# Sixteen more tokens through row gathers in the expert stage of a streaming encoder layer

## The chip, the cores and the metric

The kernel runs on one core of a Trainium2 chip. The metric is the device time of one execution in microseconds, as the median of several runs. Engines are named as in the profile: PE (TensorE matmuls), PEld (its weight loads), DVE (VectorE), ACT (ScalarE), POOL (GpSimd), SP (SyncE, here only a queue of transfers).

## The reference, cut to what matters

One layer with 256 prompt tokens and 64 sample tokens, width 2048: a norm and input projection, differential attention and an S5 state-space mixer, an output projection with residual, and then PEER expert retrieval. Only the last part is touched:

```
q = (xt @ w_peer_q).reshape(T, 8, 2, 128)            # T = 320 tokens
s = einsum('thcd,hcnd->thcn', q, peer_keys)          # top 16 of each half, then top 16 of the sums
eidx, g = ...                                        # 8 heads x 16 experts of 16384, softmax gates
act = gelu(einsum('td,thkd->thk', x, peer_u[eidx]))
out = einsum('thk,thkd->td', g * act, peer_v[eidx])
```

Each token uses 128 experts (8 heads times 16), each of them one row of `peer_u` and one of `peer_v`, 2048 numbers (8 KB) long.

## The kernel before

**Two ways to the same experts.** For the 256 prompt tokens all 16384 experts are computed densely. They are taken in 128 blocks of 128 experts. For each block a *first product* gives the hidden values (128 experts by 256 tokens, contracted over 16 chunks of 128 of the width) and a *second product* adds gated hidden values times `peer_v` into the outputs. For the 64 sample tokens only the chosen rows are read, by *row gathers*: `PICKED` = 64 indirect transfers of `peer_u` rows and 64 of `peer_v` rows. A gather brings 128 rows of 8 KB, one for each partition; partitions 0 to 63 hold one half of the 64 tokens' picks and partitions 64 to 127 the other.

**Precision.** Every float32 operand is split into a high and a low fp32r part. ACT writes the high part of a weight piece (`high_piece`, L534), and DVE (`low`, L951) or, up to the end of the first section's first products, POOL (`low_parts`, L503) writes the low part. A block of weights is 1 MB and has four pieces of 128 by 512; `w_parts` holds four pieces, so piece q of the next block can be converted only after PE has used piece q of this block. The raw blocks come over the SP queue into a ring of four.

**Sections.** The blocks are taken in sections of 48, 48 and 32 (`SECS`): all first products of a section, then all its second products. In section 0 a first product is 48 matmuls of 256 columns (`product`, L1613 to L1615: high by high, high by low, low by high). In sections 1 and 2 it is 16 pairs, one matmul of 512 columns with both token parts side by side and one of 256 (L1978, L1979). A second product is 24 matmuls of 512 columns (L1999 to L2001). `both_of(dc)` is the place of chunk dc of the tokens, 512 words: 256 high, 256 low.

**The order on each engine is written out by hand.** In a *first-product block* b of sections 1 and 2 it is:

```
DVE: low q0, folded(b-2), low q1, low q2, [gathered], [evacuate, b<=6], low q3
ACT: high q0 of b+1, gelu(b-1), high q1, q2, q3 of b+1, low_half_out(b)
```

`folded` adds the two psum halves of a hidden block, `gelu` waits for it, and `low_half_out` copies a half out of PSUM. In a *second-product block* k it is:

```
DVE: low q0, weighted(k+1), low q1, hidden_low(k), low q2, [gathered], low q3
ACT: hidden_high(k+1), [gates_in], high q0 to q3 of the next block
```

`weighted` multiplies the hidden block with its gates and `hidden_high`, `hidden_low` split it. The gates of eight expert blocks (one *chunk*) are read back from a scratch tensor by `gates_in`, 1 MB each, into one of two buffers `gstream`.

**Gates.** They are made in section 0, blocks 25 to 37: DVE builds one-hot matrices for 8 tokens at a time, PE multiplies them (`spread_gates`, L1953, a batch of 4 tokens, 64 batches), ACT copies them and writes them out. DVE picks the sample tokens' experts after that (`picks_of(2)`); at block `SAMPLE_IDS` = 46 ACT issues four small transfers that put indices and gates into gather layout.

**Gathers.** `gather_at` gives each gather a block: the n-th of `peer_u` goes to slot 6 + 88n//64, where slots 0 to 47 are the second products of section 0 and 48 to 95 the first products of section 1. The `peer_v` gathers have the same slots over section 1's second products, section 2's first products (48 to 79) and its second products (80 on). `gathered(g)` (L1541 for `peer_u`, a product with a sum along the row; L1546 for `peer_v`, a multiply and add) runs on DVE between low q2 and low q3 of its block. POOL issues a gather as soon as DVE has used the one three before it.

**After a section** `evacuate` adds the eight PSUM banks to `acc` on DVE: two in block 0 of the next first products and one in each of blocks 1 to 6.

Of the kernel before, what the change touches and what calls it, by code (L numbers as in the profile page):

```python
# [7 lines left out]
F32 = mybir.dt.float32  # L8
# [8 lines left out]
P = 128  # L17
# [51 lines left out]
def gate_batches(block):  # L69

    blocks, total = GATE_LAST - GATE_FIRST + 1, TP // 4
    return [m for m in range(total) if GATE_FIRST + m * blocks // total == block]


def gather_at(section, product, k):
# [8 lines left out]
    return [PICKED * late + n for n in range(PICKED) if 6 + n * 88 // PICKED == slot]  # L84


def build(nc, io):
# [8 lines left out]
    with ctx:  # L96
# [130 lines left out]
        H = ex(0, max(SECS) * TP).rearrange("p (i t) -> p i t", i=max(SECS))  # L227
        gstream = [ex(12288 + GI * TP * i, GI * TP) for i in range(2)]
# [9 lines left out]
        eid_f, eid = ex(28872, PICKS), ex(29000, PICKS, U32)  # L238
        ids = ex(29128, PICKED, U32)
        gs_, dots, coef = (ex(29192 + PICKED * i, PICKED) for i in range(3))  # L240
# [211 lines left out]
        def _(pool):  # L452
# [42 lines left out]
            pool.memset(ones2, 1.0).then_inc(S["ones"], 1)  # L495

# [11 lines left out]
            pool.wait_ge(S["sid"], 64)  # L508
            pool.wait_ge(S["x_sv"], 16)
            pool.dma_start(acc, io["x_tmp"][:, :, 0:TP]).then_inc(S["acc_in"], 16)  # L510
            pool.wait_ge(S["xs_sv"], 16)
            for half in range(2):
                pool.dma_start(xs[64 * half:64 * half + 64, :], io["xs_tmp"]).then_inc(S["xs_in"], 16)
            pool.wait_ge(S["gs_mm"], TP // 4)
            for g in range(2 * PICKED):
                b, k = g % 3, g % PICKED
                if g >= 3:
                    pool.wait_ge(S["row_used"], g - 2)
                table = io["peer_u_rows"] if g < PICKED else io["peer_v"].rearrange("k p n -> (k p) n")
# [4 lines left out]
        def _(act):  # L524
# [277 lines left out]
            def normed_high(i):  # L802

                act.wait_ge(S["w_used"], 4 * (B_PQ + 12 + i) + 4)
                for dc in PQ_ORDER[4 * i:4 * i + 4]:
                    act.wait_ge(S["xn2"], dc + 1)
                    act.activation(both_of(dc)[:, 0:TP], xn2T[:, dc, 0:TP], ACT.Copy).then_inc(S["x2_hi"], 1)
# [28 lines left out]
            def gelu(s, k):  # L836

                if s == 0:
                    act.wait_ge(S["w_used"], 4 * (a_block(s) + k + 1))
                    act.activation(H[:, k, :], bank(k % 2, TP), ACT.Gelu_apprx_tanh).then_inc(S["h_g"], 1)  # L840
# [4 lines left out]
            def low_half_out(s, k):  # L845
                act.wait_ge(S["w_used"], 4 * (a_block(s) + k + 1))
                act.activation(H[:, k, :], psum[:, k % 2, TP:COLS], ACT.Copy).then_inc(S["h_c"], 1)

            def hidden_high(s, k):
# [5 lines left out]
                act.activation(h_parts[:, k % 2, 0, :], H[:, k, :], ACT.Copy).then_inc(S["h_hi"], 1)  # L855
# [14 lines left out]
            def gates_in(c):  # L870
# [3 lines left out]
                act.dma_start(gstream[c % 2], io["g_tmp"][c].rearrange("p b x -> p (b x)")).then_inc(S[f"gm{c % 2}"], 16)  # L874

            act.wait_ge(S["x_sv"], 16)
            for s in range(SECTIONS):
# [3 lines left out]
                for b in range(n):  # L881
# [16 lines left out]
                    if s == 0 and 1 <= b <= 4:  # L898
                        act.wait_ge(S["xs_tr"], b)
                        act.activation(xs_rows[0:T_SAMPLE, 512 * (b - 1):512 * b], psum[0:T_SAMPLE, 2 + b % 2, :], ACT.Copy).then_inc(S["xs_rows"], 1)  # L900
                    if s == 0 and b == 5:
                        act.wait_ge(S["xs_rows"], 4)
                        act.dma_start(io["xs_tmp"], xs_rows[0:T_SAMPLE, :]).then_inc(S["xs_sv"], 16)
# [5 lines left out]
                    if s == 0:  # L909
                        if b == GATE_LAST + 2:  # L910
                            act.wait_ge(S["gw0"], 16 * (GTB // 2))
                            act.wait_ge(S["gw1"], 16 * (GTB // 2))
                            gates_in(0)
                            gates_in(1)
                        if b == SAMPLE_IDS:
                            act.wait_ge(S["eid"], 1)
                            act.wait_ge(S["picks"], NT)
                            for half in range(2):
                                to, of = slice(64 * half, 64 * half + 64), slice(PICKED * half, PICKED * (half + 1))
                                act.dma_start(ids[to, :], eid[0:T_SAMPLE, of]).then_inc(S["sid"], 16)  # L920
                                act.dma_start(gs_[to, :], gate[0:T_SAMPLE, 2, of]).then_inc(S["sid"], 16)
# [3 lines left out]
                for k in range(n):  # L925
# [7 lines left out]
                    if s == 1 and k == 1:  # L933
                        act.wait_ge(S["row_used"], PICKED)
                        act.activation(coef, dots, ACT.Gelu_apprx_tanh).then_inc(S["gelu_s"], 1)
                    if s == 2 and k == 21:
                        act.wait_ge(S["row_used"], 2 * PICKED)
# [9 lines left out]
        def _(dve):  # L947
# [460 lines left out]
            def normed_low(i):  # L1408
                for k in range(4 * i, 4 * i + 4):
                    dc = PQ_ORDER[k]  # L1410
                    dve.wait_ge(S["x2_hi"], k + 1)
                    tt(both_of(dc)[:, TP:], xn2T[:, dc, 0:TP], both_of(dc)[:, 0:TP].bitcast(F32), ALU.subtract).then_inc(S["x2_lo"], 1)
# [77 lines left out]
            for e in range(TP // 8):  # L1490
# [12 lines left out]
            chain(dve.scalar_tensor_tensor(eid_f[0:T_SAMPLE, :], pick_i[0:T_SAMPLE, 2, :], float(PK), pick_j[0:T_SAMPLE, 2, :], ALU.mult, ALU.add))  # L1503
            dve.tensor_copy(eid[0:T_SAMPLE, :], eid_f[0:T_SAMPLE, :]).then_inc(S["eid"], 1)
# [8 lines left out]
            def weighted(s, k):  # L1513
# [3 lines left out]
                h = H[:, k, :].rearrange("p (b t) -> p b t", t=GT)  # L1517
                if g % GI == 0:
                    dve.wait_ge(S[f"gm{c % 2}"], 16 * (c // 2 + 1))
                dve.wait_ge(S["h_g"], g + 1)  # L1520
                gate_k = gstream[c % 2].rearrange("p (b i t) -> p b i t", i=GI, t=GT)[:, :, g % GI, :]
                tt(h, h, gate_k, ALU.mult).then_inc(S["e_w"], 1)

            def folded(s, k):

                dve.wait_ge(S["h_c"], SEC_AT[s] - SEC_AT[1] + k + 1)
                tt(H[:, k, :], bank(k % 2, TP), H[:, k, :], ALU.add).then_inc(S["h_f"], 1)

            def hidden_low(s, k):

                dve.wait_ge(S["h_hi"], SEC_AT[s] + k + 1)
                tt(h_parts[:, k % 2, 1, :], H[:, k, :], h_parts[:, k % 2, 0, :].bitcast(F32), ALU.subtract).then_inc(S["h_lo"], 1)

            def gathered(g):

                row, k = rows[g % 3], g % PICKED
                dve.wait_ge(S[f"gr{g % 3}"], 16 * (g // 3 + 1))
                if g == 0:
                    dve.wait_ge(S["xs_in"], 32)
                if g < PICKED:  # L1540
# [590 lines left out]
```

## Time and profile before

| | |
|---|---|
| median of 3 runs | 2260.94 us (2259.35 to 2263.97) |
| profiled execution | 2260.43 us, span 2258.4 us |
| busy share of the span | PE 96%, DVE 75%, ACT 50%, POOL 25% |
| transfers | 540.68 MB, mean 239 GB/s |
| TensorE clock granted | 0.99 |
| section 0, first products | 731 to 1091 us |
| section 0, second products | 1091 to 1360 us |
| section 1, first and second products | 1360 to 1630, 1630 to 1891 us |
| section 2, first and second products | 1891 to 2076, 2076 to 2254 us |

Times inside the span count from its start. The busy shares are averages over stages with different limits, so the stages are read one by one. Matmuls overlap, so the pace of PE is read from the distance between starts and not from their durations.

### The profile page before, as it was taken

To read this page: it belongs to the slowest core of one execution; us is meant where nothing else is said; L and a number is where in the kernel's file an instruction comes from. 1 tells how busy PE (TensorE), PEld (TensorE's weight loads), DVE (VectorE), ACT (ScalarE), POOL (GpSimd) and SP (SyncE) were. 2 spreads that over 40 slices of the span, in tenths; PEclk is the share of its full clock that TensorE was granted. 3 is DMA by queue.
4 is the path that set the end of the run, shared out by engine and by line. 5 is a ranking of instruction groups with operands and counts; after the bars stand their busy time and mean duration, and the time that the engine had idled before them with its cause. 6 is when DMAs were issued, how large, how long until landed. Compare 5 with 4: busy or idle time off the path is not lost.

```text
span 2258.4 us, 34739 instructions
## 1 busy us (share of the span) xinstructions
PE 2173.6 (96%) x12707; PEld 1904.0 (84%) x12707; DVE 1700.1 (75%) x2971; ACT 1123.7 (50%) x2106; POOL 573.7 (25%) x437
## 2 busy tenths in 40 slices
PE   8799899899999989999999999999999999999998
PEld 7685787779899989999888888888888888888887
DVE  6947874665566982888398888878778888878966
ACT  5233445654544544554455554555555554555554
POOL 1002420000276897558311111111101111112100
PEclk9999999899999999999999999999999999999999
DMA  7542237223443544776788997888778998787864
GB/s 299 117 117 76 82 108 242 82 75 127 170 152 132 172 154 168 224 235 220 276 338 351 369 361 301 324 323 338 286 293 346 364 354 331 306 329 307 344 221 160
DMA packets 127253, 540.68 MB, mean 239 GB/s; under 512 B 27728, under 2 KB 62080, under 8 KB 66144
## 3 DMA queue, kind: packets, MB, share of 16 engines
q1 hardware_dynamic: 62608, 361.76, 44.8%
q0 software_dynamic: 19888, 139.85, 15.0%
q10 hardware_dynamic: 44640, 37.56, 5.4%
q8 instruction: 67, 1.10, 0.2%
q14 instruction: 50, 0.41, 0.1%
HBM read 510.17 MB, written 28.38 MB: 238 GB/s over the span
## 4 chain that ended last, share of the span: by engine, by line
PE 53%; issue 20%; POOL 12%; DVE 11%; ACT 2%; DMA 1%; ACTq 0%; POOLq 0%; SPq 0%; DVEq 0%
POOL w_parts L503 12%; PE psum L1999 10%; PE psum L1978 10%; PE psum L2001 10%; PE psum L2000 10%; PE psum L1979 5%; DVE experts L951 5%; DVE w_parts L951 3%; ACT w_parts L534 1%; PE psum L1637 1%; DVE experts L1546 1%; PE psum L1639 1%; PE psum L1638 1%; DMA ring<-in_w_in 1%; DVE experts L1541 1%
## 5 line engine op out<-in xcount | busy, mean ns | idle before, releaser
L534 ACT ACTIVATE w_parts<-ring 128x512 fp32r<-128x512 f32 x1296 | 805.5, 630 | 817.9 <-PE psum L2001 339.7
L951 DVE TENSOR_TENSOR w_parts<-ring,w_parts 128x512 fp32r<-128x512 f32 x1040 | 700.6, 691 | 395.3 <-ACT w_parts L534 389.9
L1978 PE MATMUL psum<-x_parts,w_parts 128*128 128x512 f32 x1280 | 449.8, 396 | 3.1 <-DVE w_parts L951 1.2
L1613 PE MATMUL psum<-x_parts,w_parts 128*128 128x256 f32 (+1 forms) x1344 | 411.8, 306 | 24.6 <-POOL w_parts L503 13.6
L503 POOL TENSOR_TENSOR w_parts<-ring,w_parts 128x512 fp32r<-128x512 f32 x256 | 361.1, 1423 | 196.7 <-ACT w_parts L534 191.2
L1999 PE MATMUL psum<-w_parts,h_parts 128*128 128x512 f32 x1024 | 399.0, 390 | 4.5 <-DVE h_parts L951 2.7
L2001 PE MATMUL psum<-w_parts,h_parts 128*128 128x512 f32 x1024 | 398.4, 389 | 0.0
L2000 PE MATMUL psum<-w_parts,h_parts 128*128 128x512 f32 x1024 | 398.4, 389 | 0.0
L1615 PE MATMUL psum<-x_parts,w_parts 128*128 128x256 f32 (+1 forms) x1344 | 397.2, 296 | 0.0
L1614 PE MATMUL psum<-x_parts,w_parts 128*128 128x256 f32 (+1 forms) x1344 | 397.1, 295 | 0.0
L1979 PE MATMUL psum<-x_parts,w_parts 128*128 128x256 f32 x1280 | 358.8, 280 | 0.0
L1978 PEld LDWEIGHTS psum<-x_parts,w_parts 128*128 128x128 f32 x1280 | 239.8, 187 | 63.0 <-DVE w_parts L951 7.0
L1613 PEld LDWEIGHTS psum<-x_parts,w_parts 128*128 128x128 f32 x1344 | 257.3, 191 | 33.5 <-POOL w_parts L503 16.6
L1614 PEld LDWEIGHTS psum<-x_parts,w_parts 128*128 128x128 f32 x1344 | 257.9, 192 | 0.7
L1615 PEld LDWEIGHTS psum<-x_parts,w_parts 128*128 128x128 f32 x1344 | 257.2, 191 | 0.0
L1979 PEld LDWEIGHTS psum<-x_parts,w_parts 128*128 128x128 f32 x1280 | 241.9, 189 | 0.0
L1999 PEld LDWEIGHTS psum<-w_parts,h_parts 128*128 128x128 f32 x1024 | 192.2, 188 | 45.9 <-DVE w_parts L951 3.1
L2001 PEld LDWEIGHTS psum<-w_parts,h_parts 128*128 128x128 f32 x1024 | 192.2, 188 | 40.1
L2000 PEld LDWEIGHTS psum<-w_parts,h_parts 128*128 128x128 f32 x1024 | 192.2, 188 | 39.7
L951 DVE TENSOR_TENSOR experts<-experts 128x256 f32<-128x256 f32 (+10 forms) x329 | 192.0, 595 | 7.2 <-ACT experts L667 2.9
L520 POOL DMA_INDIRECT experts<-in_peer_v,experts x64 | 76.8, 1199 | 458.3 <-DVE experts L1546 376.6
L520 POOL DMA_INDIRECT experts<-in_peer_u_rows,experts x64 | 73.4, 1146 | 421.8 <-DVE experts L1541 420.9
(237 smaller groups left out, 2521.8 us busy)
## 6 DMA issues: line engine op xcount, KB each, us to landing
ring<-in_peer_u SPq DMA_DIRECT2D x128, 1024.0 KB, 4.8
ring<-in_peer_v SPq DMA_DIRECT2D x128, 1024.0 KB, 5.1
ring<-in_w_in SPq DMA_DIRECT2D x31, 1024.0 KB, 4.9
ring<-in_w_out SPq DMA_DIRECT2D x16, 1024.0 KB, 4.8
ring<-in_w_pq SPq DMA_DIRECT2D x16, 1024.0 KB, 4.8
g_tmp<-experts ACTq DMA_DIRECT2D x16, 1024.0 KB, 6.1
experts<-g_tmp ACTq DMA_DIRECT2D x16, 1024.0 KB, 8.0
experts<-in_xT SPq DMA_DIRECT2D x7, 640.0 KB, 10.0
```

What stands on the lines that cost most here:

```text
L503: pool.tensor_tensor(w_parts[:, q, 1, :], ring[:, k, 512 * q:512 * (q + 1)], w_parts[:, q, 0, :].bitcast(F32), ALU.subtract).then_inc(S["w ...
L520: pool.indirect_dma_start(rows[b], None, table, bass.IndirectOffsetOnAxis(ap=ids[:, k:k + 1], axis=0)).then_inc(S[f"gr{b}"], 16)
L534: act.activation(w_parts[:, q, 0, :], ring[:, b % SLOTS, 512 * q:512 * (q + 1)], ACT.Copy).then_inc(S["w_hi"], 1)
L951: return dve.tensor_tensor(out, a, b, op)
L1613: pe.matmul(out, w_parts[:, q, 0, c], moving(0), start=start, stop=False)
L1614: pe.matmul(out, w_parts[:, q, 0, c], moving(1), start=False, stop=False)
L1615: return pe.matmul(out, w_parts[:, q, 1, c], moving(0), start=False, stop=stop)
L1978: pe.matmul(bank(b % 2), w_parts[:, q, 0, 128 * d:128 * d + 128], both_of(dc), start=dc == 0, stop=False)
L1979: ins = pe.matmul(bank(b % 2, TP), w_parts[:, q, 1, 128 * d:128 * d + 128], both_of(dc)[:, 0:TP], start=False, stop=dc == DC - 1)
L1999: pe.matmul(out, high, w_parts[:, q, 0, :], start=first, stop=False)
L2000: pe.matmul(out, high, w_parts[:, q, 1, :], start=False, stop=False)
L2001: ins = pe.matmul(out, low, w_parts[:, q, 0, :], start=False, stop=last)
```

## The change

- The last 16 prompt tokens (`XT`; `TD` = 240 are left) leave the dense part and go through row gathers too. Their 128 experts are laid over 8 groups of 16 partitions (`XPARTS`), so they need 16 more gathers (`EXTRA`) of each table: `GATHERS` = 80 instead of 64 per table, in slots 6 + 88n//80, the extra ones first. DVE does 80 + 80 `gathered` instead of 64 + 64.
- The first products take 240 columns instead of 256, and 480 instead of 512. The second products keep their matmuls; the stationary columns of the 16 tokens are zero. The gates have 60 batches instead of 64 (`GTB` = 15), and hidden operations on ACT and DVE have 240 columns.
- The 16 tokens' outputs are in 128 partial rows in `extra_rows`. A new `extra_outputs` adds them into PSUM with a 0/1 matrix `fold`: four float32 matmuls of 512 columns in section 2 after its first four second products.
- Space: one `gstream` buffer is left for odd chunks. Gates of even chunks go into 256-word gaps between the token parts (`spaces`): two transfers instead of one, and `weighted` takes two operations there (224 and 16 columns).
- ACT issues more transfers in section 0: at block 39 one more for the gates and 8 for `extra_rows`; at block 46 twenty small ones instead of four. POOL's queue has one more (`fold`) ahead of the gathers. DVE has two more small operations for the indices.

The core of the diff:

```diff
+XT = 16
+TD = T_PROMPT - XT
+XPARTS = P // XT
-GTB = TP // GT
+GTB = TD // GT
+GATHERS = PICKED + PICKS // XPARTS
+EXTRA = PICKS // XPARTS
-    return [PICKED * late + n for n in range(PICKED) if 6 + n * 88 // PICKED == slot]
+    return [GATHERS * late + n for n in range(GATHERS) if 6 + n * 88 // GATHERS == slot]
-            return x_flat[:, word:word + 2 * TP]
+            return x_flat[:, word:word + 2 * TD]
+        spaces = x_flat.bitcast(F32).rearrange("p (a c) -> p a c", a=8)[:, :, 1024:1280]
 # ACT, gates_in
-                act.dma_start(gstream[c % 2], io["g_tmp"][c].rearrange("p b x -> p (b x)")).then_inc(S[f"gm{c % 2}"], 16)
+                if c % 2:
+                    act.dma_start(gstream, io["g_tmp"][c].rearrange("p b x -> p (b x)")).then_inc(S["gm1"], 16)
+                else:
+                    act.dma_start(spaces[:, 0:7, :], io["g_tmp"][c][:, 0:14, :].rearrange("p (a b) x -> p a (b x)", b=2)).then_inc(S["gm0"], 16)
+                    act.dma_start(spaces[:, 7, 0:GI * GT], io["g_tmp"][c][:, 14, :]).then_inc(S["gm0"], 16)
 # ACT, block 39 (GATE_LAST + 2)
                             gates_in(0)
                             gates_in(1)
+                            act.wait_ge(S["xs_sv"], 16)
+                            for part in range(XPARTS):
+                                act.dma_start(extra_rows[XT * part:XT * part + XT, :], io["xs_tmp"][0:XT, :]).then_inc(S["xr"], 16)
 # ACT, block 46 (SAMPLE_IDS), after the four transfers of the sample tokens
+                            for part in range(XPARTS):
+                                to, of = slice(XT * part, XT * part + XT), slice(EXTRA * part, EXTRA * (part + 1))
+                                act.dma_start(ids[to, 0:EXTRA], eid[P - XT:P, of]).then_inc(S["sid"], 16)
+                                act.dma_start(gs_[to, 0:EXTRA], gate[P - XT:P, 1, of]).then_inc(S["sid"], 16)
 # DVE, weighted
-                tt(h, h, gate_k, ALU.mult).then_inc(S["e_w"], 1)
+                if c % 2:
+                    tt(h, h, gstream.rearrange("p (b i t) -> p b i t", i=GI, t=GT)[:, :, i, :], ALU.mult).then_inc(S["e_w"], 1)
+                else:
+                    first = h[:, 0:14, :].rearrange("p (a b) t -> p a b t", b=2)
+                    tt(first, first, spaces[:, 0:7, :].rearrange("p a (b i t) -> p a b i t", i=GI, t=GT)[:, :, :, i, :], ALU.mult)
+                    tt(h[:, 14, :], h[:, 14, :], spaces[:, 7, GT * i:GT * (i + 1)], ALU.mult).then_inc(S["e_w"], 1)
 # PE, first products of sections 1 and 2
-                            pe.matmul(bank(b % 2), w_parts[:, q, 0, 128 * d:128 * d + 128], both_of(dc), start=dc == 0, stop=False)
-                            ins = pe.matmul(bank(b % 2, TP), w_parts[:, q, 1, 128 * d:128 * d + 128], both_of(dc)[:, 0:TP],
+                            pe.matmul(bank(b % 2, 2 * TD), w_parts[:, q, 0, 128 * d:128 * d + 128], both_of(dc), start=dc == 0, stop=False)
+                            ins = pe.matmul(bank(b % 2, TD), w_parts[:, q, 1, 128 * d:128 * d + 128], both_of(dc)[:, 0:TD],
                                             start=False, stop=dc == DC - 1)
+            def extra_outputs():
+                pe.wait_ge(S["acc_in"], 32)
+                pe.wait_ge(S["row_used"], GATHERS + EXTRA)
+                for q in range(4):
+                    pe.matmul(bank((2 * q + 3) % 8), fold, extra_rows[:, COLS * q:COLS * (q + 1)], start=False, stop=False)
```

## Rows read from the trace of the kernel before

**Rows 1.** Windows by stage: us, busy PE, PEld, DVE, ACT, POOL, clock, DMA share, GB/s.

```profile
731.00:1091.00 360.00, 342.53 (x2858) 339.81 (x2856) 264.99 (x483) 185.66 (x328) 271.14 (x189) 1.00 0.59 195
...
1360.00:1630.00 270.00, 268.64 (x1536) 234.70 (x1536) 216.10 (x315) 142.29 (x288) 38.11 (x33) 1.00 0.83 321
...
1891.00:2076.00 185.00, 183.16 (x1027) 156.96 (x1025) 149.05 (x192) 95.00 (x192) 26.45 (x23) 1.00 0.82 319
```

**Rows 2.** Timeline of PE: start, duration, instruction.

```profile
850.31 0.28 PE L1613 MATMUL psum<-x_parts,w_parts 128*128 128x256 f32 x1
...
860.39 0.28 PE L1613 MATMUL psum<-x_parts,w_parts 128*128 128x256 f32 x1
...
948.69 1.95 PE L1953 MATMUL psum<-experts 128*128 128x128 f32 x16
950.39 0.36 PE L1613 MATMUL psum<-x_parts,w_parts 128*128 128x256 f32 x1
```

**Rows 3.** Timeline of ACT in section 0's second products.

```profile
1159.13 0.40 ACT L855 ACTIVATE h_parts<-experts 128x256 fp32r<-128x256 f32 x1
...
1164.57 0.40 ACT L855 ACTIVATE h_parts<-experts 128x256 fp32r<-128x256 f32 x1
```

**Rows 4.** Timeline of POOL: the freest run, then windows where DVE picks experts.

```profile
1076.30 10.60 POOL L503 TENSOR_TENSOR w_parts<-ring,w_parts 128x512 fp32r<-128x512 f32 x8 [0.18 <-ACT w_parts L534]
...
785.00:805.00 20.00, 15.55 (x123) 14.95 (x124) 19.76 (x24) 6.31 (x12) 20.00 (x12) 1.00 0.34 114
```

**Rows 5.** Timeline of ACT at blocks 39 and 46, PE after it.

```profile
1039.73 0.92 ACTq L874 DMA_DIRECT2D experts<-g_tmp  x2
...
1084.95 0.50 ACTq L920 DMA_DIRECT2D experts<-experts  x1
...
1088.23 0.42 ACT L855 ACTIVATE h_parts<-experts 128x256 fp32r<-128x256 f32 x1 [2.44 <-issue]
...
1090.65 0.63 ACT L534 ACTIVATE w_parts<-ring 128x512 fp32r<-128x512 f32 x1 [0.43 <-PE psum L1615]
...
1091.27 0.47 PE L1999 MATMUL psum<-w_parts,h_parts 128*128 128x512 f32 x1 [0.66 <-issue]
```

**Rows 6.** Timeline of the SP queue: one of three like constants in a row.

```profile
29.00 0.43 SPq L371 DMA_DIRECT2D small<-in_dmask  x1
```

**Rows 7.** Timeline of DVE and ACT in a first-product block with a gather.

```profile
1501.52 1.29 DVE L951 TENSOR_TENSOR w_parts<-ring,w_parts 128x512 fp32r<-128x512 f32 x2 [1.00 <-ACT w_parts L534]
...
1506.14 0.42 DVE L951 TENSOR_TENSOR experts<-psum,experts 128x256 f32<-128x256 f32 x1
1507.57 1.29 DVE L951 TENSOR_TENSOR w_parts<-ring,w_parts 128x512 fp32r<-128x512 f32 x2 [1.00 <-ACT w_parts L534]
...
1506.60 0.42 ACT L843 ACTIVATE experts<-experts 128x256 f32<-128x256 f32 x1 [2.18 <-DVE experts L951]
```

**Rows 8.** Timeline of DVE: gathers with an evacuation, then those of `peer_v`.

```profile
1371.87 2.28 DVE L1541 SCALAR_TENSOR_TENSOR experts<-experts 128x2048 f32<-128x2048 f32 x1
...
1378.52 2.28 DVE L1541 SCALAR_TENSOR_TENSOR experts<-experts 128x2048 f32<-128x2048 f32 x1
...
1997.04 2.34 DVE L1546 SCALAR_TENSOR_TENSOR experts<-experts 128x2048 f32<-128x2048 f32 x1
2003.14 2.35 DVE L1546 SCALAR_TENSOR_TENSOR experts<-experts 128x2048 f32<-128x2048 f32 x1
...
2077.75 2.35 DVE L1546 SCALAR_TENSOR_TENSOR experts<-experts 128x2048 f32<-128x2048 f32 x1
...
2083.09 2.35 DVE L1546 SCALAR_TENSOR_TENSOR experts<-experts 128x2048 f32<-128x2048 f32 x1
```

**Rows 9.** Windows with transfers in section 0's second products.

```profile
1133.00:1355.00 222.00, 222.00 (x981) 183.83 (x980) 197.91 (x306) 115.89 (x204) 34.64 (x30) 1.00 0.91 357
1149.32:1154.76 5.44, 5.44 (x25) 4.50 (x24) 4.36 (x6) 2.84 (x6) 0.00 (x0) 1.00 1.00 367
...
1209.16:1214.60 5.44, 5.44 (x25) 4.50 (x24) 4.36 (x6) 2.84 (x6) 0.00 (x0) 1.00 1.02 428
```

More of the change, by code:

```diff
@@ L225, in ex @@
             return r if dt == F32 else r.bitcast(dt)
-        H = ex(0, max(SECS) * TP).rearrange("p (i t) -> p i t", i=max(SECS))
-        gstream = [ex(12288 + GI * TP * i, GI * TP) for i in range(2)]
+        H = ex(0, max(SECS) * TD).rearrange("p (i t) -> p i t", i=max(SECS))
+        gstream = ex(14336, GI * TD)
+        extra_rows = ex(12288, D)
+        fold = ex(11520, P)
         acc = ex(16384, DC * TP).rearrange("p (a b) -> p a b", a=DC)
@@ L237, in build @@
         gT, iT, jT = (ex(28104 + TP * i, TP) for i in range(3))
-        eid_f, eid = ex(28872, PICKS), ex(29000, PICKS, U32)
-        ids = ex(29128, PICKED, U32)
-        gs_, dots, coef = (ex(29192 + PICKED * i, PICKED) for i in range(3))
+        eid_f, eid = ex(11648, PICKS), ex(11776, PICKS, U32)
+        ids = ex(28872, GATHERS, U32)
+        gs_, dots, coef = (ex(28872 + GATHERS * (i + 1), GATHERS) for i in range(3))
         def a_block(s):
@@ L1489, in _ @@
             eqA = psum[:, 5:7, :].rearrange("p b (t j) -> p (b t) j", t=4)
-            for e in range(TP // 8):
+            for e in range(TD // 8):
                 eight = slice(8 * e, 8 * e + 8)
@@ L1534, in gathered @@
             def gathered(g):
-                row, k = rows[g % 3], g % PICKED
+                k = g % GATHERS
+                extra = k < EXTRA
+                row = rows[g % 3]
+                of, to = (extra_rows, extra_rows) if extra else (xs, accs)
                 dve.wait_ge(S[f"gr{g % 3}"], 16 * (g // 3 + 1))
                 if g == 0:
+                    dve.wait_ge(S["xr"], 16 * (NT + XPARTS))
+                if g == EXTRA:
                     dve.wait_ge(S["xs_in"], 32)
-                if g < PICKED:
-                    dve.scalar_tensor_tensor(row, row, 1.0, xs, ALU.mult, ALU.mult, accum_out=dots[:, k:k + 1]).then_inc(S["row_used"], 1)
-                elif k == 0:
-                    dve.tensor_scalar(accs, row, coef[:, 0:1], None, ALU.mult).then_inc(S["row_used"], 1)
+                if g < GATHERS:
+                    dve.scalar_tensor_tensor(row, row, 1.0, of, ALU.mult, ALU.mult, accum_out=dots[:, k:k + 1]).then_inc(S["row_used"], 1)
+                elif k in (0, EXTRA):
+                    dve.tensor_scalar(to, row, coef[:, k:k + 1], None, ALU.mult).then_inc(S["row_used"], 1)
@@ L1544, in gathered @@
                 else:
                     dve.wait_ge(S["row_used"], g)
[L1546 removed]
+                    dve.scalar_tensor_tensor(to, row, coef[:, k:k + 1], to, ALU.mult, ALU.add).then_inc(S["row_used"], 1)
             def evacuate(s, p):
@@ L2047, in _ @@
                     residual_rows()
+                if s == SECTIONS - 1:
+                    extra_outputs()
                 with pe.Fori(1, n // SLOTS - 1) as i:
@@ L2092 @@
     arrays = {
-        "x_rows": rows,
+        "x_rows": rows, "fold": np.concatenate([np.zeros((P, P - XT), np.float32), np.tile(np.eye(XT, dtype=np.float32), (XPARTS, 1))], 1),
         "xT": x.T.reshape(DC, P, T).transpose(1, 0, 2), "ident": np.eye(P, dtype=np.float32), "iota": np.arange(P, dtype=np.float32), "rope": rope.reshape(P, -1),
```

64 lines of the change are left out of this document (34 added, 30 removed).

## The prediction

> **What bounds the kernel now.** I read the stage windows first, then the starts of the matmuls, then DVE and ACT in one block of each kind, the small transfers of section 0, and last the transfer windows.
>
> PE is busy for 342.5 of 360 us in section 0's first products, 268.6 of 270 in section 1's and 183.2 of 185 in section 2's [rows 1], always at the full granted clock. So PE sets the pace almost everywhere. Its price per column comes from starts. From the first to the last start in [rows 2] are 28 triplets in 10.08 us: 0.360 us for three matmuls of 256 columns, 0.120 each. A second product of 24 matmuls of 512 columns repeats every 5.44 us [rows 3], 0.2267 each. The difference is 0.1067 us for 256 columns, or 0.417 ns a column, beside about 13 ns that every matmul pays. A block of first products is 48 times 0.120 = 5.76 us in section 0 and 16 times (0.2267 + 0.120) = 5.55 us in sections 1 and 2.
>
> But PE is not alone. In a first-product block of section 1 that has a gather, DVE returns to the same point (low q1) after 1507.57 - 1501.52 = 6.05 us [rows 7], longer than PE's 5.55. The rows show why this isn't PE's doing: `folded` ends at 1506.56, ACT's `gelu` (L843) had waited 2.18 us for it, starts at 1506.60, and only behind it comes the high part of q1 for which DVE sits idle 1.00 us. The loop is folded, gelu, high q1, low q1, low q2, gather, low q3, low q0, folded, and nothing of PE is in it. A gather block costs this loop 0.50 us more than PE takes; a block without a gather lets it catch up. Today about three blocks of four have a gather, never more than three in a row, so the lag stays under about 1.5 us and PE hardly sees it. With an evacuation in the block the distance is 6.65 us [rows 8], and of `peer_v` gathers it is 6.10 [rows 8].
>
> **Section 0, first products.** Each of 48 x 48 matmuls loses 16 columns, 6.7 ns: 0.32 us a block, 15.4 us. The gate batches fall from 64 to 60; two batches take 950.39 - 948.69 = 1.70 us [rows 2], so 3.4 us. Against this stand three things.
>
> First, POOL. Its freest run is 8 low parts in 10.60 us [rows 4], 1.33 each from start to start, 5.32 us a block, just under the new 5.44. Where DVE picks experts POOL is slower: 12 parts fill all of 20 us [rows 4], PE works 15.6 us of them. There PE's saving is worth nothing. There are three such stretches (this one, one of 16 us and one of 12); with 28 parts in them, 0.08 us less of PE each, and with the parts around them and the smaller head start of PE I take back 3.4 us (bounds: 0 if POOL catches up, 6 if the free stretches too run at 1.33).
>
> Second, block 39. ACT issues 9 more transfers behind `gelu`. Two take 0.92 us now [rows 5]. Elsewhere small ones in a row take from 0.43 us each (constants on SP) [rows 6] to 0.82 (the four at block 46, from 1084.95 to 1088.23) [rows 5]. At 0.46 each ACT is away for 0.4 + 0.9 + 4.1 us, then needs 0.63 for the high part [rows 5] and POOL 1.3 for the low part [rows 4], 7.3 us in all, while PE has four converted pieces, 5.44 us: a stall of 1.9. At 0.82 each it is 5.1. I take 3.0.
>
> Third, block 46. Today ACT's four issues already reach to the edge: `hidden_high` starts at 1088.23 and PE starts the second products 3.04 us later, after 0.66 us of waiting [rows 5]. So each further issue delays PE by its whole length. DVE and PE wait behind ACT here, and POOL's gathers behind the last landing, but their first user is six blocks later. 16 more issues at 0.60, between the 0.43 and the 0.82 of the rows, make 9.6, and block 47's shorter 5.44 us adds 0.3 to the wait: 9.9 us (7.2 to 13.4).
>
> The two small DVE operations and the shorter conversions lie beside PE work; without that cover they would cost some 0.8 us, at the 0.42 us of a larger operation [rows 7].
>
> **First products of section 1.** PE's block falls by 16 x 48 columns, 0.32 us, to 5.23. The loop falls only by 1/16 of two operations of 0.42 us: 0.03, to 6.02. Each gather block now lags by 0.79 us, with an evacuation by 1.39 (6.65 - 6.05 = 0.60 more). Gathers sit in ten blocks of eleven; in section 1 the slots without one are 49, 60, 71, 82 and 93 to 95. PE waits once the lag is beyond what the four pieces in flight cover. I take 1.0 us for that, since three blocks in a row at 0.5 pass unseen and a run with evacuations does not; a free block gives back at most this. Lag: slot 48 with two evacuations 2.0; slot 49 -0.9; 50 to 54, 7.0; 55 to 59, 4.0; three runs of ten 23.7; returned at 60, 71 and 82, 3.0; covered at the end, 1.0. That is 31.8 us of waiting. 48 x 5.23 + 31.8 + 0.4 for the change of stage = 283 us, where it was 270 [rows 1]: **13 us slower** although PE has 15.4 us less work. With 1.5 us of cover it is 10.5; PE's own wait would move to low q3, behind the gather.
>
> **First products of section 2.** Likewise with 6.07: 32 x 5.23 = 167.4, lag 0.84 a gather, 29 gathers and the eight evacuations, 24.7 of waiting, and 0.8 at the change: 193 us for 185 [rows 1], **8 us slower** (6 at least).
>
> **Second products.** PE's work is the same. DVE's freest gather block takes 2083.09 - 2077.75 = 5.34 us [rows 8] without an idle moment. Two operations of 0.42 us get 1/16 shorter; in even chunks `weighted` gets a second operation, bounded by its share of columns, 16/256 of 0.42 us = 0.03, and by a whole 0.42; it is small, so I take 0.08. So 5.29 to 5.37, still under 5.44: nothing, but by a hair. At the upper bound even chunks would need 5.71, 0.27 us over PE in some 44 blocks with a gather, 12 us. `extra_outputs`: a float32 batch of gates is 4 x 128 columns in 0.85 us [rows 2], so four matmuls of 512 columns are 3.4 us on PE, not covered. Its wait on `row_used` ends long before.
>
> **Transfers.** A second-product block in the gather range moves 1.049 MB of weights, 10/11 of a 1.049 MB gather and 0.12 MB of gates: 2.12 MB in 5.44 us, 390 GB/s. Today it is 357 with a DMA share of 0.91 [rows 9]; the same share per byte gives 0.99. Windows at full share carry between 367 and 428 GB/s [rows 9]. At 428 there is room; at 367 a block needs 5.79 us, 0.35 more in about 97 blocks, 34 us. The four-deep ring and three row buffers carry over bursts, so I take 4 us. In the first products the loop's 6.02 us asks for 348 GB/s at most and hides it. The rate is a place where the Trainium skill speaks against the change: "DMA: Bandwidth & Descriptors", "Where 436 GB/s comes from", gives some 358 GB/s per core as what binds transfers from HBM. By that, as an estimate, 2.12 MB would take 5.9 us and the time would come out near 2330. The trace disagrees: a whole block ran at 428.
>
> **The sum.** -15.4 - 3.4 + 3.4 + 3.0 + 9.9 + 13 + 8 + 3.4 + 4 = +25.9 us. On the profiled execution's 2260.4 (0.5 under the median, inside the spread of the runs) that is **2286 us**, 1.1% slower.
>
> **The rivals.**
> - *PE rules and the loop gives way (faster).* If DVE and ACT keep up with 5.23 us, sections 1 and 2 gain 80 x 0.32 = 25.6 instead of losing 21, and transfers are free: 2286 - 46.6 - 4 = 2235. For it: PE is busy 99% there. Against it: the 1.00 us of idle DVE in every gather block [rows 7]. It decides where the loop is under 5.23 + 1/10 of the cover; it is 6.02. Chance 0.06.
> - *Cheap issues, more cover (no change).* Both ACT series hidden or nearly (-12.9), transfers free (-4), cover of 1.5 us (-4.5): 2265. For it: the constants' 0.43 us. Against: 0.82 in the very place. Chance 0.09.
> - *Transfers bind the second products.* With an effective 367 to 380 GB/s: 2300 to 2316. For it: a window of 367 GB/s with its share full. Against: another of 428 [rows 9]. Chance 0.16.
> - *The skill's 358 GB/s:* the same mechanism at a limit under the slowest full window, 5.9 us for 97 blocks: 2330. Chance 0.03.
> - *The gathers bring nothing off PE*, because the second products keep their columns: that is part of the forecast and no case of its own.
> - The forecast, 2268 to 2300: 0.66.
>
> **How the numbers follow.** A measurement here tells about 0.2%, 4.5 us. Faster than 2256.4 is the first rival with little else: 0.07. Within is most of the second's lower side: 0.08. Slower 0.85. The range of 8 in 10 goes from 2264 to 2308: below by cheap issues and the larger cover, above by ACT's dearer issues (+5.6), a dear second `weighted` (+12) and part of the transfer case.
>
> **What the profile after would show.** Gather blocks of section 1's first products 6.0 us apart in runs of ten; PE waiting for DVE's low parts there, about 30 us; section 1's first products some 283 us, section 2's 193; ACT away for some 13 us around block 46 and PE waiting after it; triplets at 0.34 us; second products still at 5.44 us with the DMA share near 1. The forecast is wrong if DVE's distance falls below 5.5 us in gather blocks, if PE does not wait after block 46, or if the second products stretch.

## The result and the profile after

The kernel after takes 2283.77 us (median of 4 runs, 2280.73 to 2288.56), the kernel before beside it 2260.14 us: ratio 1.0098, 95% interval 1.008 to 1.0116. It is 1% slower; 2286 us were forecast. The profiled execution took 2281.69 us with a span of 2279.9.

From the page of the kernel after: busy time by engine, then the chain that ended last.

```profile
span 2279.9 us, 34871 instructions
...
PE 2156.0 (95%) x12683; PEld 1885.7 (83%) x12683; DVE 1758.7 (77%) x3079; ACT 1104.3 (48%) x2102; POOL 603.0 (26%) x471
...
PE 39%; DVE 23%; issue 20%; POOL 12%; ACT 4%; ACTq 1%; DMA 1%; POOLq 0%; SPq 0%; DVEq 0%
```

PE lost 17.6 us of work (2173.6 before) and the span grew by 21.5. DVE now holds 23% of the chain; it held 11% before. Stage by stage, the windows of the kernel after (columns as in [rows 1]):

```profile
731.00:1085.90 354.90, 326.94 (x2825) 324.37 (x2824) 262.30 (x482) 182.47 (x326) 267.48 (x192) 0.96 0.61 198
1085.90:1357.51 271.61, 270.82 (x1216) 224.99 (x1217) 241.00 (x388) 135.10 (x238) 49.22 (x44) 0.99 0.94 372
1357.51:1638.74 281.23, 264.86 (x1537) 230.57 (x1537) 230.78 (x332) 134.34 (x288) 47.06 (x41) 1.00 0.88 337
1638.74:1900.92 262.18, 261.40 (x1152) 216.24 (x1153) 241.45 (x351) 136.29 (x243) 45.61 (x39) 1.00 0.92 365
1900.92:2093.65 192.73, 177.36 (x1025) 153.49 (x1025) 160.25 (x199) 89.22 (x192) 33.39 (x29) 1.00 0.87 335
2093.65:2279.90 186.25, 179.71 (x776) 146.67 (x776) 140.99 (x224) 88.32 (x157) 10.37 (x9) 0.99 0.68 249
```

In section 1's first products, where [rows 1] had PE busy for 268.6 of 270 us, it is now busy for 264.9 of 281.2 us. The second products of section 1, where PE has the same work as before, last 262.2 us in both kernels.

The table has the stages of each profiled execution, from first matmul to first matmul, in us (section 0's first products from 731). One stage of one execution varies: kernels with the same first products of section 0 differ there by up to 5 us (351.5 in e1, 356.4 in e3).

| | s0 first | s0 second | s1 first | s1 second | s2 first | s2 second to the end | median of runs |
|---|---|---|---|---|---|---|---|
| before | 360.3 | 269.3 | 269.6 | 262.1 | 184.3 | 181.8 | 2260.1 to 2265.0 |
| after | 354.9 | 271.6 | 281.2 | 262.2 | 192.7 | 186.2 | 2283.8 |
| e1_gelu_late | 351.5 | 271.7 | 256.2 | 262.2 | 172.2 | 186.5 | 2229.1 |
| e2_before_gelu_late | 358.0 | 269.4 | 266.3 | 262.1 | 181.0 | 184.6 | 2261.4 |
| e3_columns_alone | 356.4 | 271.6 | 263.8 | 262.2 | 179.3 | 185.3 | 2249.4 |
| e5_gathers_alone | 359.8 | 269.3 | 284.5 | 262.2 | 194.7 | 184.2 | 2288.5 |
| e4_small_on_pool | 345.4 | 269.3 | 281.0 | 262.2 | 192.7 | 187.8 | 2270.4 |
| e6_twenty_issues | 370.0 | 270.8 | 269.8 | 262.1 | 184.1 | 183.4 | 2276.4 |
| e7_best | 345.3 | 283.7 | 252.0 | 262.2 | 172.1 | 184.9 | 2230.9 |
| e8_gates_earlier | 342.4 | 272.2 | 255.2 | 262.2 | 170.3 | 185.0 | 2222.2 |
| e9_xr_on_act | 342.1 | 269.3 | 256.3 | 262.1 | 170.3 | 184.9 | 2219.0 |

The loop of the forecast stands in the timeline of DVE in section 1's first products, with one row of ACT's below:

```profile
1504.21 1.29 DVE L973 TENSOR_TENSOR w_parts<-ring,w_parts 128x512 fp32r<-128x512 f32 x2 [0.99 <-ACT w_parts L545]
1505.42 2.29 DVE L1575 SCALAR_TENSOR_TENSOR experts<-experts 128x2048 f32<-128x2048 f32 x1
...
1507.63 1.29 DVE L973 TENSOR_TENSOR w_parts<-ring,w_parts 128x512 fp32r<-128x512 f32 x2
1508.84 0.40 DVE L973 TENSOR_TENSOR experts<-psum,experts 128x240 f32<-128x240 f32 x1
1510.23 1.30 DVE L973 TENSOR_TENSOR w_parts<-ring,w_parts 128x512 fp32r<-128x512 f32 x2 [0.99 <-ACT w_parts L545]
...
1509.28 0.40 ACT L854 ACTIVATE experts<-experts 128x240 f32<-128x240 f32 x1 [2.70 <-DVE experts L973]
```

From low q1 to low q1 it is 6.02 us, 0.03 less than in [rows 7] as forecast, and again there is the 0.99 us in which DVE stands idle for a high part that waits behind `gelu` (L854), which waits for `folded` at 1508.84. What is new is who pays. The waits of the same stage (engine, what waited, for whom, us in sum, times, longest):

```profile
PEld psum L2012 <- DVE w_parts L973: 28.3, 40, 1.2
PE psum L2012 <- DVE w_parts L973: 15.4, 33, 0.5
```

PE's weight loads wait 28.3 us in all for DVE's low parts; before, the same row had 3.4 us. The matmuls' own waits for them are another 15.4 us.

### The profile page after: what moved, and what is told of

Same layout as the page of the kernel before. It is cut to its first block, busy times and chain, and to the rows that moved or that the text cites. A ratio compares the mean times of both kernels' runs of the same rounds, so it can differ in the third digit from the quotient of the medians.

```text
span 2279.9 us, 34871 instructions
## 1 busy us (share of the span) xinstructions
PE 2156.0 (95%) x12683; PEld 1885.7 (83%) x12683; DVE 1758.7 (77%) x3079; ACT 1104.3 (48%) x2102; POOL 603.0 (26%) x471
## 4 chain that ended last, share of the span: by engine, by line
PE 39%; DVE 23%; issue 20%; POOL 12%; ACT 4%; ACTq 1%; DMA 1%; POOLq 0%; SPq 0%; DVEq 0%
POOL w_parts L513 12%; PE psum L2033 10%; PE psum L2035 10%; PE psum L2034 10%; DVE w_parts L973 9%; DVE experts L973 6%; DVE experts L1575 4%; DVE experts L1580 3%; ACT w_parts L545 2%; ACT experts L854 1%; PE psum L1671 1%; PE psum L2012 1%; PE psum L1673 1%; PE psum L1672 1%; DMA ring<-in_w_in 1%
## 5 line engine op out<-in xcount | busy, mean ns | idle before, releaser
L2012 PE MATMUL psum<-x_parts,w_parts 128*128 128x480 f32 x1280 | 434.3, 389 | 29.9 <-DVE w_parts L973 27.5
L1647 PE MATMUL psum<-x_parts,w_parts 128*128 128x240 f32 (+1 forms) x1344 | 407.0, 303 | 24.3 <-POOL w_parts L513 13.3
L513 POOL TENSOR_TENSOR w_parts<-ring,w_parts 128x512 fp32r<-128x512 f32 x256 | 355.3, 1402 | 187.5 <-ACT w_parts L545 185.3
L1649 PE MATMUL psum<-x_parts,w_parts 128*128 128x240 f32 (+1 forms) x1344 | 394.9, 294 | 0.0
L1648 PE MATMUL psum<-x_parts,w_parts 128*128 128x240 f32 (+1 forms) x1344 | 394.5, 294 | 0.0
L2013 PE MATMUL psum<-x_parts,w_parts 128*128 128x240 f32 x1280 | 349.2, 273 | 0.0
L1647 PEld LDWEIGHTS psum<-x_parts,w_parts 128*128 128x128 f32 x1344 | 258.2, 192 | 33.1 <-POOL w_parts L513 16.3
L2033 PEld LDWEIGHTS psum<-w_parts,h_parts 128*128 128x128 f32 x1024 | 193.2, 189 | 58.2 <-issue 15.4
L531 POOL DMA_INDIRECT experts<-in_peer_v,experts x80 | 92.6, 1158 | 455.8 <-DVE experts L1580 375.0
L531 POOL DMA_INDIRECT experts<-in_peer_u_rows,experts x80 | 92.1, 1151 | 424.4 <-DVE experts L1575 423.5
L1580 DVE SCALAR_TENSOR_TENSOR experts<-experts 128x2048 f32<-128x2048 f32 x78 | 183.0, 2346 | 0.0
```

Of the source, the lines that this page charges most:

```text
L513: pool.tensor_tensor(w_parts[:, q, 1, :], ring[:, k, 512 * q:512 * (q + 1)], w_parts[:, q, 0, :].bitcast(F32), ALU.subtract).then_inc(S["w ...
L1580: dve.scalar_tensor_tensor(to, row, coef[:, k:k + 1], to, ALU.mult, ALU.add).then_inc(S["row_used"], 1)
L1647: pe.matmul(out, w_parts[:, q, 0, c], moving(0), start=start, stop=False)
L1648: pe.matmul(out, w_parts[:, q, 0, c], moving(1), start=False, stop=False)
L1649: return pe.matmul(out, w_parts[:, q, 1, c], moving(0), start=False, stop=stop)
L2012: pe.matmul(bank(b % 2, 2 * TD), w_parts[:, q, 0, 128 * d:128 * d + 128], both_of(dc), start=dc == 0, stop=False)
```

## The experiments

### The order of gelu

In both kernels one line moves, in ACT's program of the first products:

```diff
                         high_piece(a + b + 1, q)
-                        if s and b and q == 0:
+                        if s and b and q == 3:
                             gelu(s, b - 1)
```

> The kernel after, with one thing moved: in the first products of sections 1 and 2 ACT's gelu stands behind the high part of q3 and no longer behind that of q0. Theory: the loop folded, gelu, high q1, low q1, gather, folded costs 6.02 us a gather block and is what ate the gain. With gelu out of it the block needs DVE's busy time alone, about 5.05 us, under PE's 5.23: section 1's first products fall from 281 to about 255 us, section 2's from 193 to about 172, the whole to about 2237 us (-47). Rival: transfers or DVE's own load bind there (383 GB/s and 97% busy would be asked); then the two stages stay above 270 and 185 us and the whole above 2262.

Measured: 2229.08 us (5 runs, 2227.11 to 2234.07), ratio to before 0.9845 (0.9829 to 0.9862). The same arithmetic as in the kernel after, 55 us less between the medians. In the profiled executions, whose spans are 48.7 us apart, the two stages make 45.6 of it: they are 256.2 and 172.2 us. DVE's timeline there:

```profile
1497.92 0.69 DVE L973 TENSOR_TENSOR w_parts<-ring,w_parts 128x512 fp32r<-128x512 f32 x1 [0.31 <-ACT w_parts L545]
1498.53 2.28 DVE L1575 SCALAR_TENSOR_TENSOR experts<-experts 128x2048 f32<-128x2048 f32 x1
...
1503.26 0.69 DVE L973 TENSOR_TENSOR w_parts<-ring,w_parts 128x512 fp32r<-128x512 f32 x1 [0.31 <-ACT w_parts L545]
1503.87 2.28 DVE L1575 SCALAR_TENSOR_TENSOR experts<-experts 128x2048 f32<-128x2048 f32 x1
```

Gather blocks are 5.34 us apart. The 0.31 us that is left of DVE's idle time is for ACT's high part, which itself waits for PE, and PE is never idle:

```profile
1400.00:1600.00 200.00, 200.00 (x1202) 180.15 (x1201) 180.81 (x256) 115.25 (x225) 39.07 (x34) 1.00 0.96 379
```

So neither DVE, 90% busy, nor the transfers, at 379 GB/s, hold PE up in this stage: the rival falls.

> The kernel before with the same move of gelu. Theory: before the change the loop was absorbed by blocks without a gather and PE waited only some 3 us in section 1's first products and some 5 in section 2's, so this brings 3 to 9 us, about 2254. Rival: the loop cost the kernel before as much as the one after; then -40 us.

Measured: 2261.42 us beside 2262.98, ratio 0.9984 (0.9972 to 0.9995). That is 1.6 us between the medians and 3.6 by the ratio (1 to 6). The two stages are shorter by 3.3 us each, but section 2's second products are longer by 2.8. The order of `gelu` cost the kernel before next to nothing and the kernel after about 50 us. The loop had been there all the time, covered by the blocks without a gather.

### Columns and gathers apart

e5 has all the gathers and no fewer columns; its extra gathers repeat earlier picks. e3 has the fewer columns and no extra gathers; it leaves out the 16 tokens' expert outputs.

```diff
 # e5_gathers_alone, from the kernel before (its changes to DVE's `gathered` are left out here)
+GATHERS = PICKED + 16
...
-    return [PICKED * late + n for n in range(PICKED) if 6 + n * 88 // PICKED == slot]
+    return [GATHERS * late + n for n in range(GATHERS) if 6 + n * 88 // GATHERS == slot]
...
-                b, k = g % 3, g % PICKED
+                b, k = g % 3, g % GATHERS % PICKED
 # e3_columns_alone, from the kernel after (the targets of its small transfers are left out here)
-GATHERS = PICKED + PICKS // XPARTS
-EXTRA = PICKS // XPARTS
+GATHERS = PICKED
+EXTRA = 0
```

> The kernel before, dense part untouched at 256 columns, with 80 and 80 gathers in the slots of the kernel after (16 of each table repeat earlier picks, so the sample tokens' expert sums are wrong by those). Theory of the loop: 6.05 us a gather block in ten of eleven, whatever the columns are, so section 1's first products take about 283 us and section 2's 194, nearly what the kernel after needs with its smaller PE work (281 and 193); the second products stay at 262; the whole about 2283 us (+22). Rival, columns count: these stages stand 15 and 10 us above those of the kernel after.

Measured: 2288.54 us beside 2265.02, ratio 1.0107 (1.0088 to 1.0125). First products 284.5 and 194.7 us, only 3.2 and 2.0 us above the kernel after, whose PE has less to do there.

> The kernel after without the 32 extra gathers and their DVE work (64 and 64 gathers in the old slots; the 16 tokens' expert outputs are left out); the 240 columns and all of ACT's transfers stay. Theory of the loop: every gather block still lags by 0.79 us and a free block gives back only about 1, so PE still waits some 16 us in section 1's first products (267 us) and 15 in section 2's (182): about 2259 us. Rival, the gathers' work alone ate the gain: 254 and 170 us there, about 2232.

Measured: 2249.44 us beside 2262.98, ratio 0.9928 (0.991 to 0.9947). First products 263.8 and 179.3 us, so even with 64 gathers only 5.9 and 4.9 us of PE's saving arrive. Both my loop theory and its rival erred in the total, but 263.8 and 179.3 lie near the theory's 267 and 182 and far from 254 and 170.

The parts don't add. Gathers alone +23.5 us, columns with ACT's issues -13.5, in sum +10; together they are +23.6 (2283.77 - 2260.14). Of the 14 us between, the stages place 5.6: the fewer columns bring 5.9 and 4.9 us in the two first-product stages where there are 64 gathers (e3 against before) and 3.2 and 2.0 us where there are 80 (after against e5). That part is the saving that PE can't cash while the loop sets the pace. The rest isn't placed. Each of the three ratios has an interval of some 4 us to either side, and by the profiled spans the gap is only 3 us (+27.4 and -8.9 apart, +21.5 together).

### The small transfers of block 46

ACT's queue in the kernel after, and PE behind it (between the second row and the fourth lie 17, of 0.61 or 0.62 us each; the third is one of them):

```profile
1069.58 0.50 ACTq L938 DMA_DIRECT2D experts<-experts  x1
...
1070.11 0.98 ACTq L939 DMA_DIRECT2D experts<-experts  x1
...
1072.42 0.61 ACTq L942 DMA_DIRECT2D experts<-experts  x1
...
1082.04 0.61 ACTq L943 DMA_DIRECT2D experts<-experts  x1
1082.69 0.40 ACT L866 ACTIVATE h_parts<-experts 128x240 fp32r<-128x240 f32 x1 [12.29 <-issue]
...
1085.90 0.76 PE L2033 MATMUL psum<-w_parts,h_parts 128*128 128x512 f32 x1 [11.04 <-DVE h_parts L973]
```

The wait is booked to DVE's `hidden_low`, which waited for ACT's `hidden_high` (L866), which waited for nothing but its own 20 issues. PE starts 3.21 us after it; it was 3.04 in [rows 5].

e4 gives the twenty transfers to POOL, e6 cuts the four of the kernel before into twenty.

```diff
 # e4_small_on_pool, after POOL's last low part (they are taken from ACT at block 46)
+            pool.wait_ge(S["eid"], 2)
+            pool.wait_ge(S["picks"], NT)
...
             pool.dma_start(fold, io["fold"]).then_inc(S["acc_in"], 16)
+            for half in range(2):
+                ...  # the same twenty dma_start, on pool
 # e6_twenty_issues, ACT at block 46
+                                for at0, at1 in ((0, 13), (13, 26), (26, 39), (39, 52), (52, 64)):
+                                    of = slice(PICKED * half + at0, PICKED * half + at1)
+                                    act.dma_start(ids[to, at0:at1], eid[0:T_SAMPLE, of]).then_inc(S["sid"], 16)
+                                    act.dma_start(gs_[to, at0:at1], gate[0:T_SAMPLE, 2, of]).then_inc(S["sid"], 16)
```

> The kernel after with the twenty small transfers of block 46 issued by POOL, behind its last low part and behind the acc and fold transfers, in place of ACT. Theory: PE's 11.0 us of waiting ahead of section 0's second products and the 2.2 us it then loses at the low clock go: -12 to -13 us, about 2271. Rival: the wait only moves, to the first gather or to acc; then less than 5 us are gained.

Measured: 2270.35 us, ratio to before 1.0029 (1.0018 to 1.0039), 13.4 us under the kernel after. PE doesn't wait at the change of stage at all, and DVE doesn't wait for a gather at slot 6. Of the gain, 9.5 us lie in section 0's first products and 2.3 in its second ones.

> The kernel before with its four small transfers of block 46 cut into twenty by columns, the same bytes, still on ACT. Theory: 16 more issues of 0.61 us hold ACT back by 9.8 us at a place without slack, PE waits as much more and starts section 0's second products at half its clock: +11 to +12.5 us. Rival: part of the wait in the kernel after came from the landing of these transfers or from DVE; then well under +9.

Measured: 2276.37 us beside 2265.02, ratio 1.0056 (1.0039 to 1.0072), +11.4. In the profile of e6, PE's row at the same place:

```profile
1101.02 0.77 PE L2001 MATMUL psum<-w_parts,h_parts 128*128 128x512 f32 x1 [11.04 <-DVE h_parts L953]
```

Adding the issues and nothing else makes the same 11.04 us, and taking them from ACT removes it: the cost of the issues is shown from both sides.

### Putting the causes together

e7 has the late `gelu`, the small transfers on POOL and also the eight `extra_rows` transfers of block 39 on POOL.

> The kernel after with gelu behind the high part of q3, the twenty small transfers on POOL, and the eight extra_rows transfers of block 39 on POOL too. Theory: the three causes add, -55 (measured for gelu), -13 (measured for the small ones) and -5 for block 39 (3.5 us of PE waiting and some us at half the clock): about 2211 us. Rival: POOL's queue is then late with the first gathers (28 issues of some 0.5 us and a landing ahead of them), DVE waits at slot 6 and the gain stops near 2220.

Measured: 2230.91 us (2219.58 to 2238.51), ratio 0.9845 (0.982 to 0.9871). That is 20 us off and no better than e1. Against e1, section 0's first products are 6.2 us shorter and its second ones 12.0 longer. Little of that is where the rival put it: DVE waits 2.2 us for the first gather. The great wait comes later. From the timelines of DVE and PE in e7:

```profile
1175.16 0.47 DVE L972 TENSOR_TENSOR experts<-experts,x_parts 128x224 f32<-128x224 f32 x2 [10.01 <-DMA x_parts<-g_tmp]
...
1176.69 0.79 PE L2032 MATMUL psum<-w_parts,h_parts 128*128 128x512 f32 x1 [9.54 <-DVE h_parts L972]
```

`weighted` waits for the gates of an even chunk. ACT issued their two transfers at 1140.07 and 1140.48. The second of them, 64 KB, landed 34.7 us after its issue. The first row is of all transfers into `x_parts` in this part of e7, the second of the 64 KB ones (L889) in the kernel after:

```profile
DMA to landing us min/median/max: 7.6/14.1/34.7
...
DMA to landing us min/median/max: 6.7/14.7/17.7
```

The windows of e7 around it, with the DMA share and GB/s last:

```profile
1160.00:1165.00 5.00, 5.00 (x24) 4.14 (x23) 4.90 (x8) 2.73 (x5) 0.78 (x1) 1.00 1.01 420
1165.00:1170.00 5.00, 2.15 (x10) 1.45 (x8) 0.16 (x1) 1.36 (x3) 0.38 (x1) 1.00 1.02 421
1170.00:1175.00 5.00, 0.00 (x0) 0.00 (x0) 0.00 (x0) 0.00 (x0) 0.00 (x0) 0.71 0.45 186
```

The transfer engines are full from the issue to 1170, some 30 us, and the gates come last. That the full engines are the cause isn't shown. In e9, below, they are as full after the issue at 1124.53, and the same 64 KB transfer lands after 19.3 us:

```profile
1124.50:1154.00 29.50, 29.50 (x132) 24.43 (x131) 29.05 (x44) 15.28 (x29) 6.06 (x6) 1.00 1.02 416
```

e8 issues gates two blocks earlier; e9 does too, but leaves the `extra_rows` transfers with ACT.

```diff
-                    if k % GI == 2 and 1 <= c < GCH - 1:
+                    if k % GI == 0 and 1 <= c < GCH - 1:
                         gates_in(c + 1)
```

> The kernel of e7_best with ACT's gates_in moved from the third block of a chunk to the first, two blocks (11 us) earlier. Theory: in e7_best's profile the 64 KB second gate transfer lands 34.7 us after its issue while all 16 transfer engines are full, DVE waits 10 us for it, PE 19.5 us in sum with what follows, part of it at half clock; eleven us more of notice removes the wait: section 0's second products fall from 283.6 to about 270 us, the whole to about 2217 us and the runs lie closer together than the 19 us of e7_best. Rival: the late landing comes from the 28 POOL transfers ahead of the gathers and the wait is then another; no gain.

Measured: 2222.20 us (2220.08 to 2227.92), ratio 0.9832 (0.9812 to 0.9853). A transfer into `x_parts` still took up to 37.7 us, but PE's wait there is 1.7 us and no longer 9.5, section 0's second products are 272.2 us and the runs lie within 8 us. The medians are 9 us apart, but the intervals of e7 and e8 overlap and one run of e7 took 2219.58: the wait may not be there in every execution, and the gain is seen in the profiled stage and not clearly in the ratios.

> As e8_gates_earlier, but the eight extra_rows transfers stay with ACT at block 39, as in the kernel after. Theory: PE waits 3.5 us there and then runs at half clock for some us: about 5 us more than e8_gates_earlier, 2222 us. Rival: POOL's longer queue costs what ACT's saves; then both are equal.

Measured: 2218.97 us (2216.37 to 2224.66), ratio 0.9813 (0.9792 to 0.9834). My expectation was wrong and its rival right: moving the eight transfers gained nothing. Both kernels need 342 us for section 0's first products. Around block 39 PE waits 3.25 and 1.66 us for POOL's low parts in e9, 4.9 in sum, and 0.94, 1.65, 1.36 and 1.66 in e8, 5.6 in sum. POOL is behind there anyway while DVE picks experts, and was so before the change. PE's waits there in the kernel before:

```profile
1049.80 0.39 PE L1613 MATMUL psum<-x_parts,w_parts 128*128 128x256 f32 x1 [1.53 <-POOL w_parts L503]
...
1056.84 0.39 PE L1613 MATMUL psum<-x_parts,w_parts 128*128 128x256 f32 x1 [1.01 <-POOL w_parts L503]
...
1060.11 0.39 PE L1613 MATMUL psum<-x_parts,w_parts 128*128 128x256 f32 x1 [1.57 <-POOL w_parts L503]
```

e9 has the lowest median of the study, 1.9% under the kernel before and 2.8% under the kernel after; its interval overlaps that of e8.

## Why the prediction was right

The range held and the forecast of 2286 is 0.1% off; as changes, +25.9 was the sum, +21.5 the difference of the profiled spans, and +23.6 that of the medians. Some of that closeness is luck, since errors in the terms cancel, above all in section 0. Point by point:

- **Section 0's first products**, -2.5 forecast (savings of 18.8, POOL 3.4, stalls 12.9), -5.4 measured. The net is near, but two of its steps are not what happened. The columns were worth more: starts of L1647 give 0.337 us a triplet, 5.39 us a block and not 5.44, so 17.8 us instead of 15.4. Two rows of the kernel after, 29 triplets apart:

```profile
859.88 0.28 PE L1647 MATMUL psum<-x_parts,w_parts 128*128 128x240 f32 x1
...
869.64 0.27 PE L1647 MATMUL psum<-x_parts,w_parts 128*128 128x240 f32 x1
```

  With the gate batches that is 21.2 us less work, yet PE's busy time fell by only 15.6 (342.5 to 326.9), and its idle time grew by 10.5 (17.5 to 28.0), which is block 46 alone. POOL's 3.4 and block 39's 3.0 never came as added waiting. What took their place is TensorE's clock, which the sum left out. In two stretches, at waits for POOL, it is at the lower level, and triplets start 0.64 us apart and not 0.337; the fifteen such distances lose 4.5 us, and with their edges they make up the missing 5.6. In the kernel before both of these windows are at the full clock:

```profile
797.20:804.00 6.80, 5.41 (x25) 5.42 (x26) 6.70 (x6) 1.28 (x3) 6.80 (x4) 0.50 0.44 157
1032.70:1039.50 6.80, 6.27 (x29) 6.27 (x30) 6.70 (x4) 2.21 (x5) 6.80 (x5) 0.50 1.07 211
```

- **Block 46**, 9.9 forecast; the wait grew by 10.4 (11.04 - 0.66), at 0.61 us an issue where 0.60 was taken. Missing in the sum were another 2.3 us in the next stage, from TensorE's clock (below).
- **Block 39**, 3.0 forecast; PE's wait is 3.5 us, but it isn't added. The kernel before has 4.1 us of waits for POOL's low parts a few blocks later (the rows under e9), and the kernel after has none above 0.5 us there. The one stall stands in for the others, and e8 against e9 shows no gain from removing the issues. As a term of the sum it was wrong.
- **Section 1's first products**, +13 forecast, +11.6 measured. The loop came out at 6.02 us as worked out. PE's free block was taken at 5.23 us; undisturbed it is 5.33 in e1, and between waits in the kernel after 5.28 on average (pairs of 0.330 us), so that a gather block lags by 0.69 to 0.79 us and not always by 0.79.
- **Section 2's first products**, +8 forecast, +8.5 measured. Of these, 2.1 us are a longer wait for `hidden_low` at the change of stage, 2.85 us where it was 0.78 before, because DVE comes out of the gather blocks late. The forecast had it unchanged at 0.8.
- **`extra_outputs`**, 3.4 forecast, 3.0 measured, from the first row to the second of the kernel after:

```profile
2117.12 3.59 PE L2054 MATMUL psum<-experts 128*128 128x512 f32 x8
2120.15 0.80 PE L2033 MATMUL psum<-w_parts,h_parts 128*128 128x512 f32 x1
```

  Another 1.5 us of section 2's second products I had not counted. They too are the clock: behind the wait of 2.85 us some eight matmuls start 0.427 us apart and not 0.227.
- **Second products**, nothing from DVE, right: 262.2 us in both. With a gather in ten of eleven blocks PE still gets a block each 5.44 us.
- **Transfers**, 4 us forecast, none seen in the kernel after. Beside the 222 us window of [rows 9], with 0.91 and 357 GB/s, the same length of the kernel after has 0.96 and 385; the forecast asked for 0.99 and 390:

```profile
1128.00:1350.00 222.00, 222.00 (x982) 183.85 (x981) 213.66 (x337) 115.33 (x205) 43.80 (x38) 1.00 0.96 385
```

  The Trainium skill ("DMA: Bandwidth & Descriptors", section "Where 436 GB/s comes from") has 358 GB/s as the limit from HBM; this trace doesn't agree, a stage of 271.6 us moved 372. The rival in which transfers bind may still have a point: in e7, with the share at 1, a small transfer came 34.7 us after its issue and PE waited 9.5 us. But the same share in e9 did no such harm.
- **The rival in which the loop gives way** was not what happened, but it became true by moving one line: its 2235 us stand beside the 2229 of e1, which keeps ACT's stalls as that rival does.

## What to carry to other kernels

An engine's idle time inside a loop across engines is a debt that the slack of other iterations pays; before adding work to such a loop, measure the distance between two like points in the heavy iteration, not the busy share. Here DVE was 80% busy and its heavy iteration was already slower than PE's. When such a loop binds, look for the wait in the middle of an in-order program whose result nobody needs soon (`gelu` here) and put it behind the work that others wait for. Count DMA issues on an engine's queue as work of that engine at its deadline: twenty tiny ones were 13.1 us.

## What the hardware showed that I had not expected

**A stall of PE costs more than its length.** Windows of the kernel after around block 46 (clock is the third number from the end):

```profile
1074.70:1080.00 5.30, 0.16 (x2) 0.00 (x0) 0.00 (x0) 0.00 (x0) 0.00 (x0) 0.73 0.28 104
1080.00:1085.80 5.80, 0.00 (x0) 0.00 (x0) 2.15 (x6) 3.03 (x7) 1.77 (x3) 0.50 0.02 1
1085.80:1090.00 4.20, 4.10 (x10) 3.26 (x11) 1.49 (x3) 0.63 (x1) 3.29 (x5) 0.50 0.90 294
1090.00:1092.00 2.00, 2.00 (x9) 1.59 (x8) 0.80 (x4) 0.63 (x1) 1.07 (x1) 0.82 1.06 375
```

In the 11 us without matmuls the granted clock falls from 2.4 to 1.2 GHz. PE then runs at the lower level for about 5 us: its first 10 or so matmuls start 0.427 us apart, not 0.227, some 2 us. Section 0's second products are 271.6 us with the stall and 269.3 without it (e4). The clock also falls around the 3.49 us at block 39 and the 2.85 us at section 2's change of stage. The length of one wait doesn't decide it. At 797.2 it falls amid three waits of 1.66, 1.38 and 1.66 us within 11 us. Amid waits of 1.67, 1.38 and 1.67 us, 42 us later, it doesn't, and neither does it in the kernel before amid 1.54, 1.01 and 1.58 us. The runs don't show why.

**The same matmuls don't always cost the same.** In section 0 three matmuls of 256 took 0.360 us and of 240 0.337: 0.0077 us for 16 columns where I had taken 0.0067. A pair of 512 and 256 took 0.347 us in section 1 of the kernel before, one of 480 and 240 0.333 in e1, which is 0.013 us for 48 columns, where by the same price it should be 0.020. But the pair itself has more than one pace. Four starts from e9, the first two from section 1 and the last two from section 2; the two of a section are 16 pairs apart:

```profile
1400.29 0.38 PE L2011 MATMUL psum<-x_parts,w_parts 128*128 128x480 f32 x1
...
1405.62 0.38 PE L2011 MATMUL psum<-x_parts,w_parts 128*128 128x480 f32 x1
...
1950.66 0.38 PE L2011 MATMUL psum<-x_parts,w_parts 128*128 128x480 f32 x1
...
1955.89 0.38 PE L2011 MATMUL psum<-x_parts,w_parts 128*128 128x480 f32 x1
```

The first 16 take 5.33 us and the others 5.23, at the same granted clock of 1.00. The second pace, 0.327 us a pair, is the one that the price of the forecast gives. Each lasts for long stretches: 0.333 through 200 us of e1, 0.327 through 125 us of e9's section 2. In the kernel after it changes where PE is held up for a low part, as from 0.327 to 0.332 at 1508. The runs don't show what sets it. A block of first products thus gained 0.21 or 0.32 us in sections 1 and 2 and 0.37 in section 0.
